# A value projection with features on the partitions, turned afterwards, for one attention group

**Profiler page.** How to read it: one execution, slowest core, us unless ns; L and a number is a source line. 1 busy time by engine, 2 the same in 40 slices (tenths; PEclk the granted TensorE clock), 3 DMA queues, 4 the chain that set the end, 5 groups by cost and what they waited for, 6 DMA issues and landing times. The chain is left out here.

```text
span 3034.9 us, 36225 instructions
## 1 busy us (share of the span) xinstructions
PE 2967.6 (98%) x13356; PEld 2326.5 (77%) x13356; DVE 1538.6 (51%) x2050; ACT 1280.4 (42%) x1887; POOL 425.1 (14%) x246
## 2 busy tenths in 40 slices
PE   7999999999999999999999999999899999999999
PEld 6876778888778776677777888887667777888887
DVE  3437767445764666655534551435654634453241
ACT  3556325333533455655534432234555544342221
POOL 5000000000100001211111222221211111222221
PEclk9999999999999999999999999999999999999999
DMA  7322113333323332122322333333112322333332
GB/s 188 85 67 70 52 47 97 98 97 98 102 84 106 88 99 64 49 71 80 102 63 90 92 97 97 97 97 97 54 52 84 98 78 70 97 97 97 97 97 91
DMA packets 464324, 264.20 MB, mean 87 GB/s; under 512 B 21291, under 2 KB 453261, under 8 KB 464177
## 3 DMA queue, kind: packets, MB, share of 16 engines
q1 hardware_dynamic: 458224, 251.14, 28.8%
q0 software_dynamic: 5952, 11.13, 1.4%
HBM read 254.85 MB, written 5.64 MB: 86 GB/s over the span
## 5 line engine op out<-in xcount | busy, mean ns | idle before, releaser
L765 POOL TENSOR_TENSOR wL<-wR,wH 128x1024 fp32r<-128x1024 f32 (+1 forms) x157 | 378.4, 2411 | 2490.5 <-ACT wH L729 2490.5
L729 ACT ACTIVATE wH<-wR 128x1024 fp32r<-128x1024 f32 (+1 forms) x476 | 491.4, 1032 | 423.2 <-DMA wR<-in_w_mlp_out_dram 196.9
L734 DVE TENSOR_TENSOR wL<-wR,wH 128x1024 fp32r<-128x1024 f32 (+3 forms) x319 | 378.5, 1187 | 382.2 <-ACT wH L729 351.6
L796 PE MATMUL ps<-uH,wH 128*128 128x512 f32 x1176 | 479.4, 408 | 6.5 <-DVE wL L734 6.0
L796 PE MATMUL ps<-uL,wH 128*128 128x512 f32 x1176 | 476.1, 405 | 0.0
L796 PE MATMUL ps<-uH,wL 128*128 128x512 f32 x1176 | 473.3, 402 | 0.0
L784 PE MATMUL ps<-uH,wH 128*128 128x512 f32 x976 | 385.5, 395 | 3.9 <-DVE wL L734 2.8
L784 PE MATMUL ps<-uL,wH 128*128 128x512 f32 x976 | 380.6, 390 | 0.0
L784 PE MATMUL ps<-uH,wL 128*128 128x512 f32 x976 | 380.4, 390 | 0.0
L796 PEld LDWEIGHTS ps<-uH,wH 128*128 128x128 f32 x1176 | 223.1, 190 | 75.4 <-issue 20.4
L784 PE MATMUL ps<-mH,wH 128*128 128x512 f32 x688 | 268.1, 390 | 2.1 <-DVE wL L734 2.1
(11 more groups left out here) (471 smaller groups left out, 4221.1 us busy)
## 6 DMA issues: line engine op xcount, KB each, us to landing
wR<-in_w_in_dram SPq DMA_DIRECT2D x185, 512.0 KB, 3.8
wR<-in_w_mlp_in_dram SPq DMA_DIRECT2D x64, 512.0 KB, 4.0
wR<-in_w_mlp_out_dram SPq DMA_DIRECT2D x64, 512.0 KB, 4.0
wR<-in_ffn_w_up_dram SPq DMA_DIRECT2D x44, 512.0 KB, 3.8
wR<-in_w_branch_dram SPq DMA_DIRECT2D x24, 512.0 KB, 3.4
wR<-in_w_out_dram SPq DMA_DIRECT2D x16, 512.0 KB, 4.1
wR<-in_ffn_w_down_dram SPq DMA_DIRECT2D x16, 384.0 KB, 3.3
wR<-in_ffn_w_down_dram SPq DMA_DIRECT2D x16, 320.0 KB, 3.1
```

What stands on the lines that cost most here:

```text
L729: st.f(st.e.activation(wH[:, slot, 0:n], wR[:, slot, 0:n], ACT.Copy), hi_ready, c + 1)
L734: st.f(st.e.tensor_tensor(wL[:, slot, 0:n], wR[:, slot, 0:n], wH[:, slot, 0:n].bitcast(F32), ALU.subtract), lo_ready, c + 1 if done is Non ...
L765: e.tensor_tensor(wL[:, slot, 0:n], wR[:, slot, 0:n], wH[:, slot, 0:n].bitcast(F32), ALU.subtract).then_inc(sem("lo_pool"), 1)
L796: ins = pe.matmul(o[:, :], w[:, k, :], x[:, k, :], start=s == 0, stop=s == 3 * KD - 1)
```

**Old kernel.**

| | before |
|---|---|
| median of 3 runs | 3039.82 us |
| profiled execution, own time | 3036.93 us |
| its span in the profile | 3034.9 us |
| TensorE busy | 2967.6 us (98%) |
| VectorE busy | 1538.6 us (51%) |
| ScalarE busy | 1280.4 us (42%) |
| GpSimd busy | 425.1 us (14%) |
| granted TensorE clock, mean | 0.995 |

**Reference program.**

```python
ATTN_GROUPS = ((128, 1), (512, 4), (2048, 16))
...
u = rmsnorm(x, ln1_g[i])
proj = u @ w_in[i]
q, k, v, pool_in, z, xbc, dt_raw, gate_pre = jnp.split(proj, split_idx, axis=-1)
...
for gi, (window, dilation) in enumerate(ATTN_GROUPS):
    hs = slice(gi * HEADS_PER_GROUP, (gi + 1) * HEADS_PER_GROUP)
    o, lse = dilated_group_attention(q[:, :, hs], k[:, :, hs], v[:, :, hs],
                                     rel_bias[:, hs], dilation, window // dilation)
```

**Patch.** The values of group 1 are projected as those of group 2 are: three tiles of 128 features by 512 tokens, written to vT, and then turned by twelve transposes into vt. The turn comes after the third step of the attention's values, before the first value step of group 1. The stream of fill work is three pieces shorter (9 in place of 12), and the fill after step 0 goes from 6 to 3. The four chunks of 768 columns become three of 1024, so that every later chunk has a number lower by one.

```diff
@@ attn_steps
         if u == 6:
-            vturn()
+            vturn(2)
         if u == 0:
-            fill(6)
+            fill(3)
             continue
...
         value(u - 1)
+        if u == 3:
+            vturn(1)
@@ order_block1
     for g in range(3):
-        for j in range(6 if g < 2 else 9):
+        for j in range(6 if g < 1 else 9):
             C.add("qkv", g, j, closes=("qkv", g, j))
-        for j in range(4 if g < 2 else 0):
+        for j in range(4 if g < 1 else 0):
             C.add("vtok", g, j, closes=("qkv", g, 9) if j == 3 else None, size=2 * GW)
-        for j in range(10 if g < 2 else 9):
+        for j in range(10 if g < 1 else 9):
             G.add("qkv", g, j)
@@ qkv_pe
-        for j in range(first, 6 if g < 2 else 9):
+        for j in range(first, 6 if g < 1 else 9):
             slot = use(pe, ("qkv", g, j))
             yield from product_thirds(pe, G("qkv", g, j), slot, uH, uL)
-        if g < 2:
+        if g < 1:
             yield from vtok_pe(pe, g)
@@ attn_pe
-        def vturn():
-            pe.wait_ge(sem("vT_ready"), 3)
+        def vturn(g):
+            pe.wait_ge(sem("vT_ready"), 3 * g)
             for t in range(NT):
-                gr = M("vt", t)
+                gr = M("vt", g, t)
@@ qkv_act
-        for n in range(6 if g < 2 else 9):
+        for n in range(6 if g < 1 else 9):
...
+            if g == 2 and n == 6:
+                e.wait_ge(misc_ready, M("vt", 1, 3).nth)
...
-        for j in range(4 if g < 2 else 0):
+        for j in range(4 if g < 1 else 0):
@@ attn_act
         def values(g):
-            follow("vt")
+            follow("vt", g)
             for t in range(NT):
-                gr = M("vt", t)
+                gr = M("vt", g, t)
                 o = gr.take(e)
-                if t == 0:
+                if t == 0 and g == 2:
                     e.wait_ge(misc_ready, M("o", 2).nth)
                 st.w()
-                gr.done(st, e.activation(vt[0][:, t, :], o[:, 0:GW], ACT.Copy))
+                gr.done(st, e.activation(vt[g % 2][:, t, :], o[:, 0:GW], ACT.Copy))
...
             out(v)
+            if u == 3:
+                values(1)
```

More of the change, by code:

```diff
@@ L291, in step_marks1 @@
     attn_steps(mark("s"), mark("t"), mark("o"), mark("lT"), mark("vt"), mark("dtT"), mark("al"), fill.take)
-    assert fill.taken == THIRDS * (10 + 9 + 13), fill.taken
+    assert fill.taken == THIRDS * (9 + 9 + 13), fill.taken
     ssd_steps(mark("bt"), mark("xt"), mark("dec"), mark("seg"), mark("pair"), mark("yT"), fill.take)
-    assert fill.taken == THIRDS * (32 + 12), fill.taken
+    assert fill.taken == THIRDS * (31 + 12), fill.taken
     return marks
@@ L341, in order_block1 @@
     none = lambda n: None
-    attn_steps(score, turned, lambda v: M.add("o", v), logs, lambda: [M.add("vt", t) for t in range(NT)],
+    attn_steps(score, turned, lambda v: M.add("o", v), logs, lambda g: [M.add("vt", g, t) for t in range(NT)],
                lambda: M.add("dtT"), lambda m: [M.add("al", m, g) for g in range(3)], none)
```

**After the run.** Change in run time: -0.33%.

The changed kernel takes 3028.15 us (median of 8 runs, 3027.06 to 3032.86); the kernel before, on the same chips, 3039.23 us (8 runs, 3037.53 to 3041.12). The ratio is 0.9967, 95% interval 0.9959 to 0.9976: 11.1 us faster, where 4.0 us were forecast. The profiled execution took 3027.84 us, with a span of 3026.1 us.

A forecast was written before the change was run, and what follows sets the result against it. The prediction took TensorE to bound the kernel where the change acts; its terms, -6.0 - 0.3 + 1.3 + 1.0 = -4.0 us, with zero for the swapped splits, gave 3035.8 us, range 3031.0 to 3041.0.

The forecast's parts named there:

- the swap of weight splits between VectorE and GpSimd: In the two later layers: single waits may move by a few us either way; zero put on it.
- The bound: Where the change acts, 140 to 160 us: TensorE busy all 20 us, ScalarE 13.34, VectorE 6.44.
- The strongest way to the other side: In each later layer TensorE waits at several tiles for a GpSimd split, 8 us in all; kernel takes 3044 us.
- The projection's own sum: Group 1's value projection and its turn on TensorE: -6.0 - 0.3 + 1.3 + 1.0 = -4.0 us.
- the twelve turns: Added on TensorE for group 1's values: 1.3 us, as the last group's take from 215.66 to 216.97.
- the 72 matmuls with plain weight loads in place of 96 with loads of 329 ns: Group 1's value projection on TensorE: 22.5 us becomes 16.5 us, 6.0 us less.
- the re-entries: Five returns of TensorE to group 1's projection after attention work, dearer in the narrow form: 0.3 us saved.
- The wait: At the fourth turn, TensorE waits for ScalarE's copy of the attention output to free its PSUM buffer: 1.0 us.

**Why the prediction was wrong.**

The forecast was 3035.8 us with a range from 3031.0 to 3041.0 and 0.65 on a change within 0.2%. The kernel came to 3028.15 us, 0.33% faster, below the range.

**The main cause, and the step that failed: the swap of weight splits between VectorE and GpSimd was given zero.** Which of the two engines makes the low part of a weight chunk goes, in the two later layers, by the parity of the chunk's number. The forecast saw that one chunk less turns the parity of every later chunk and called the effect a few us either way. By the medians it is the larger half of the gain. With the swap alone, the first block untouched, the kernel took 3032.74 us against 3038.81 (6.1 us less); with the new projection alone it took 3034.26 us (4.55 us less); together that is 10.6 of the measured 11.1 us. Each of the two is clear of zero, but their intervals, 3.0 to 8.5 us and 0.6 to 6.1 us, overlap, so which is the larger is not shown beyond the medians. Within the swap a single chunk counts: with the ninth chunk of each later layer (the first of the differential attention's projections) alone moved from VectorE to GpSimd, the kernel took 3033.18 us against 3038.80 (5.6 us less), and with the first eight moved but not the ninth 3037.82 us against 3038.81, a ratio of 0.9998 with an interval from 0.9989 to 1.0008.

**Why that one chunk.** At 1187.85 us of the kernel before, VectorE made this chunk's low part (1.23 us) just ahead of six rotary steps, and behind them in its order stood the reduction (maximum) of the first attention scores. GpSimd's two splits began at 1188.92 us, when the split on VectorE was nearly over, and two rotary steps ran into them: 1.98 and 2.69 us in place of 0.69. The steps ended at 1197.04 us, the reduction at 1198.67, and only then could ScalarE take the exponentials and free a PSUM buffer for the next scores, for which TensorE idled 3.08 us:

```profile
1198.76 0.69 ACT L3033 ACTIVATE gpr<-ps,stt 128x512 f32<-128x512 f32 x1 [6.61 <-DVEq L3069]
```

With the chunk on GpSimd, the first two rotary steps are over before GpSimd starts and the third has begun, and the chain on VectorE is shorter by the split and by 1.2 us of stretching (1.29 + 2.00 before, 1.20 + 0.92 with the chunk moved alone). TensorE waits longer for the chunk, but the later wait vanishes. In waits of TensorE that is 1.37 + 3.08 = 4.45 us before, 2.80 with the chunk moved alone and 3.27 in the changed kernel. The instructions of TensorE around this stretch moved closer by nearly the same: by 1.7 us with the chunk moved alone and by 1.3 us in the changed kernel. The clock takes no part in this in the first later layer, as each of the three traces has one stretch at its lower level there.

**The bound was read from the wrong place for this term.** The forecast took TensorE for the limit where the projection is, which held. It never looked at the stretch where the swap acts. A windows row of the kernel before shows VectorE 15.14 us busy of 20 there, TensorE only 15.55, and the clock granted at 0.91 on average:

```profile
1186.00:1206.00 20.00, 15.55 (x69) 10.99 (x68) 15.14 (x16) 11.99 (x20) 7.59 (x3) 0.91 0.18 52
```

In such a stretch a split moved off VectorE can shorten the kernel. The strongest way to the other side was that TensorE would wait 8 us in all for GpSimd's splits and the kernel take 3044 us. It had the kind of wait right (1.9 us longer in each layer) and missed that TensorE was to wait behind it anyway.

**The projection's own sum was right in size.** Forecast: 4.0 us less. In the traces TensorE gained 4.0 us over the changed place (a shift of 0.24 us ahead of it, 4.27 us behind it), and the kernel with the projection alone is 4.55 us faster. Term by term: the twelve turns cost 1.29 us, forecast 1.3, and there is a wait of 0.90 us, forecast 1.0; this leaves 6.2 us for the 72 matmuls with plain weight loads in place of 96 with loads of 329 ns and for the re-entries (the first matmul after attention work), where 6.3 were forecast. The strided load is the cause: in group 0 the same 384-column matmul with adjacent columns as weights (loads of 188 ns) came every 0.174 us, in group 1 every 0.234. The wait was forecast at the wrong place, and that its size fits is luck: the fourth turn waited for nothing, but a value step 20 us earlier waited 0.90 us for ScalarE, which had gained a copy of vT (0.60 us) between its copies of probabilities.

**A race adds to it in the second later layer.** The swapped chunk brings 1.7 us there once more (the chunk moved alone); another 1.7 us come behind 2159 us. In the kernel before, GpSimd began a split at 2158.80 us and VectorE a rotary step at 2158.86, which then took 2.89 us:

```profile
2158.86 2.89 DVE L2881 TENSOR_TENSOR qk_d<-qk_d,rs 128x512 f32<-128x512 f32 x1
```

```profile
2158.80 2.40 POOL L765 TENSOR_TENSOR wL<-wR,wH 128x1024 fp32r<-128x1024 f32 x1 [10.06 <-ACT wH L729]
```

With the projection alone changed, the same step came first, 0.31 us ahead of the split, and took 0.69 us:

```profile
2154.59 0.69 DVE L2887 TENSOR_TENSOR qk_d<-qk_d,rs 128x512 f32<-128x512 f32 x1
```

```profile
2154.90 2.62 POOL L767 TENSOR_TENSOR wL<-wR,wH 128x1024 fp32r<-128x1024 f32 x1 [8.98 <-ACT wH L731]
```

TensorE gained 1.6 us in that trace over the next 25 us. VectorE's step also came first in the traces of the changed kernel, of the whole swap, of the swap for nine chunks and of the ninth chunk alone, with 1.7 us gained each time; it came second in the kernel before, and with the swap for the first eight or the first two chunks, where nothing was gained. So the race is part of the ninth chunk's 5.6 us, about a third by these traces, and may be part of what separates 4.55 us from 4.0. What decides it is not shown, nor how often it goes which way, since each kernel has one trace. As the race is won in the traces of both halves of the change, and can be won only once in the whole, the sum of 6.1 and 4.55 us may count it twice.

The Trainium skill, in "SBUF — State Buffer", section "Who interferes with whom", states that a tensor_tensor of VectorE with both inputs in SBUF contends with GpSimd's reads. The traces agree: the stretched steps have two SBUF inputs, while the step that reads PSUM (raw<-ps,cs_g) kept 0.69 us at 1189.18, beside GpSimd's split. The Trainium skill says on the same page, in section "SBUF: two separate sides", that whichever of the two starts first holds the port pair that both use until its instruction is over. The two pairs of rows from the second layer agree: that order decided between 2.89 and 0.69 us for VectorE, and between 2.40 and 2.62 us for GpSimd.

**What to carry to other kernels.**

Where work is dealt out by a running number (parity, slot), a change that adds or removes one item deals out everything after it anew; follow that to the stretches where an engine is short of time, and price it there, not from averages. A projection whose stationary operand is read with a stride can be worth turning around when its matmuls come slower than the same matmuls with adjacent columns (0.234 against 0.174 us here); count columns and weight loads, and then look for the copy on another engine that the turn puts ahead of a critical one. When two engines share a resource, what is moved from one to the other changes who comes first, and that can be worth more than the moved work. When two traces are compared between two instructions, take the ends outside every wait that changed, and look at the granted clock on both sides.

**What the runs showed of the hardware.**

- Loading 128x128 stationary weights that lie four columns apart took 329 ns against 188 ns for adjacent ones; matmuls of 384 columns behind such loads came every 0.234 us, behind adjacent ones every 0.174 us, and those of 512 columns behind plain loads every 0.229 us.
- A VectorE tensor_tensor of 128x512 with two SBUF inputs took 0.69 us alone and up to 2.89 us when GpSimd's split had begun 0.06 us before it.
- A move of one weight split of 1.23 us from VectorE to GpSimd, where it takes 2.4 to 2.7 us, in each of two layers shortened the kernel by 5.6 us: over twice the time that VectorE was spared.
- Behind a wait of 3.08 us the granted clock of TensorE was 0.50 (1.2 GHz) from 1201 to 1204 us in the kernel before, and its 512-column matmuls came every 0.43 us in place of 0.23; behind a wait of 3.12 us in the kernel with the projection alone it stayed at 1.00.
